# Recurrent heads: the scores' diagonal and first level as one set of products

**Trace summary.** The page is one execution under the profiler, slowest core; times in us unless marked ns, Lnnn a source line. Parts: engine busy times, 40 slices in busy tenths (PEclk is TensorE's granted clock), DMA queues, the critical chain, the costliest instruction groups (busy, mean ns, idle before and its releaser), DMA issues.

```text
span 2785.4 us, 40554 instructions
## 1 busy us (share of the span) xinstructions
PE 2675.6 (96%) x16541; PEld 2553.9 (92%) x16541; DVE 1291.3 (46%) x1503; ACT 647.1 (23%) x949; POOL 995.4 (36%) x413
## 2 busy tenths in 40 slices
PE   8998999999999999999999999968999999999997
PEld 6986599999999999989989899957999999999997
DVE  3986636322222222375666676664452222222226
ACT  4013714110001000153333334442230001000102
POOL 2543352576667666400000000011434434443442
PEclk9998999999999999999999999988999999999998
DMA  3342032233333334231212111202101111111111
GB/s 140 108 89 66 1 114 87 99 144 113 143 121 143 113 145 156 79 124 69 77 63 71 62 62 69 77 32 86 46 31 48 47 43 53 44 46 38 53 46 70
DMA packets 89296, 223.87 MB, mean 80 GB/s; under 512 B 23031, under 2 KB 38584, under 8 KB 89016
## 3 DMA queue, kind: packets, MB, share of 16 engines
q1 hardware_dynamic: 69600, 178.56, 18.3%
q10 hardware_dynamic: 19576, 43.65, 4.3%
HBM read 163.41 MB, written 58.74 MB: 80 GB/s over the span
## 4 chain that ended last, share of the span: by engine, by line
PE 84%; DVE 10%; ACT 3%; issue 2%; POOL 1%; DMA 0%; DVEq 0%; ACTq 0%; SPq 0%; POOLq 0%
PE ps L343 51%; PE ps L352 7%; PE ps L1762 6%; PE ps L1823 4%; PE ps L423 3%; PE ps L456 3%; DVE lev L1889 3%; PE ps L470 2%; ACT lev L2016 2%; DVE ck L1889 1%; PE ps L1094 1%; DVE raw L1889 1%; PE ps L1863 1%; PE ps L1431 1%; DVE cum L1889 1%
## 5 line engine op out<-in xcount | busy, mean ns | idle before, releaser
L259 POOL TENSOR_TENSOR w_hi<-w_raw,ones 128x1024 fp32r<-128x1024 f32 x148 | 362.3, 2448 | 1620.7 <-PE ps L343 664.1
L343 PE MATMUL ps<-a_hi,w_hi 128*128 128x352 f32 x1896 | 613.6, 324 | 7.2 <-POOL w_lo L261 4.6
L343 PE MATMUL ps<-a_hi,w_lo 128*128 128x352 f32 x1896 | 610.6, 322 | 0.0
L343 PE MATMUL ps<-a_lo,w_hi 128*128 128x352 f32 x1896 | 609.1, 321 | 0.0
L261 POOL TENSOR_TENSOR w_lo<-w_raw,w_hi 128x1024 fp32r<-128x1024 f32 x148 | 378.4, 2556 | 11.6
L343 PEld LDWEIGHTS ps<-a_hi,w_hi 128*128 128x128 f32 x1896 | 356.4, 188 | 8.8 <-POOL w_lo L261 4.0
L343 PEld LDWEIGHTS ps<-a_lo,w_hi 128*128 128x128 f32 x1896 | 358.4, 189 | 0.0
L343 PEld LDWEIGHTS ps<-a_hi,w_lo 128*128 128x128 f32 x1896 | 356.4, 188 | 0.0
L716 ACT ACTIVATE sq<-ssq 128x1056 f32<-128x1056 f32 x64 | 69.7, 1089 | 1213.7 <-DVE ssq L681 1213.7
L343 PE MATMUL ps<-h_hi,w_hi 128*128 128x352 f32 x1056 | 342.4, 324 | 0.1
L343 PE MATMUL ps<-h_hi,w_lo 128*128 128x352 f32 x1056 | 339.7, 322 | 0.0
(11 more groups left out here) (298 smaller groups left out, 4351.5 us busy)
## 6 DMA issues: line engine op xcount, KB each, us to landing
w_raw<-w SPq DMA_DIRECT2D x156, 512.0 KB, 3.5
p_raw<-w SPq DMA_DIRECT2D x32, 512.0 KB, 4.4
w_hi_scratch<-p_hi SPq DMA_DIRECT2D x32, 512.0 KB, 2.7
w_lo_scratch<-p_lo SPq DMA_DIRECT2D x32, 512.0 KB, 3.5
w_hi<-w_hi_scratch SPq DMA_DIRECT2D x32, 512.0 KB, 4.0
w_lo<-w_lo_scratch SPq DMA_DIRECT2D x32, 512.0 KB, 4.9
x_scratch<-x ACTq DMA_DIRECT2D x16, 528.0 KB, 3.1
x<-x_scratch ACTq DMA_DIRECT2D x16, 528.0 KB, 7.7
```

What stands on the lines that cost most here:

```text
L259: pool.tensor_tensor(hi, whole, bc(ones[:, 0:P], 1, KC), ALU.mult).then_inc(hi_made, 1)
L343: mm = pe.matmul(tiles[:, t], wt[:, b, w], at_[:, k, cols], start=(n == 0 and i == 0), stop=(n == len(ks) - 1 and i == 2))
```

**Starting point.**

| what | value |
|---|---|
| time, median of 3 runs | 2786.84 us (2778.07 to 2790.39) |
| the profiled execution's span | 2785.4 us |
| TensorE matmul busy | 2675.6 us (96%) |
| VectorE busy | 1291.3 us (46%) |
| ScalarE busy | 647.1 us (23%) |
| chain that ended last | PE 84%, DVE 10%, ACT 3%, issue 2% |
| projection tiles of the heads (L1762) in that chain | 6% of the span |
| level scores (L1823) in that chain | 4% of the span |
| mean granted TensorE clock | 0.978 |

**Computes.**

```python
qf = silu(q); kf = (1 - lb) * sigmoid(-fz)
log_f = logaddexp(log(max(lb, LOG_FLOOR)), log1p(-lb) + log_sigmoid(fz))
b = cumsum(log_f)                                   # within a chunk
decay = exp(where(causal, b[:, None] - b[None], NEG_INF))
scores = einsum('thd,shd,tshd->hts', qf, kf, decay)
o = einsum('hts,shv->thv', scores, v) + einsum('thd,hdv->thv', qf * exp(b), S)
S = exp(b_last) * S + einsum('shd,shv->hdv', kf * exp(b_last - b), v)
```

**Patch.** The diagonal's products and its multiplication by the identity go. Level 1 now has two buffers: keys in `lev[:, 1]` (even rows exp of -ck, that is k; odd rows k divided by that row's decay) and queries in `qdec` (even rows q, odd rows q times that row's decay). Their products hold the diagonal and the first level, and one masked copy per chunk set, whose mask now has the diagonal too and which covers all columns, takes both. `att` is set to zero once, ahead of the heads. The exponents of level 1 need no cumulated sum: `right1` is gone, `left1` is one addition ahead of the scan, and level 2's exponents come behind `score_in1`. `ecum`, which writes `qdec`, waits for `score1`.

```diff
-        V = ["soft_neg", "nlk", "logsig", "gap", "query", "floor", "logf", "cum", "ck", "left1", "right1"]
+        V = ["soft_neg", "nlk", "logsig", "gap", "query", "floor", "logf", "left1", "cum", "ck", "score_in1", "left2", "right2"]
...
-        PE_ORDER = ("g0 vturn g1 g2 g3 diag g4 score1 g5 score2 g6 score3 g7 score4 kturn g8a score5 g8b score6 g9a "
+        PE_ORDER = ("g0 vturn g1 g2 g3 g4 score1 g5 score2 g6 score3 g7 score4 kturn g8a score5 g8b score6 g9a "
...
-            def diag():
-                hv.wait(pe, "query", h)
-                ha.wait(pe, "key", h)
-                ha.wait(pe, "vtok_s", h)
-                for c in range(NC + 1):
-                    w = P if c < NC else NS
-                    cols = slice(c * P, c * P + w)
-                    mm = pe.matmul(chunk_out(5, c, w)[0:w], lev[:, 1, cols], q[:, cols], start=True, stop=True)
-                ht.done(mm, "diag")
-
             def score(l):
                 x_ = lev[:, l % 2]
+                y_ = qdec if l == 1 else x_
+                if l == 1:
+                    ha.wait(pe, "exp_l1", h)
                 hv.wait(pe, f"score_in{l}", h)
...
-                    mm = pe.matmul(chunk_out(PAIR_OF[l], c), x_[:, cols], x_[:, cols], start=True, stop=True)
+                    mm = pe.matmul(chunk_out(PAIR_OF[l], c), x_[:, cols], y_[:, cols], start=True, stop=True)
...
                 def right(ap):
-                    return ap.rearrange("p c (n f t) -> p c n f t", f=2, t=half)[:, :, :, 1]
+                    return ap.rearrange("p c (n f t) -> p c n f t", f=2, t=half)[:, :, :, 1] if l > 1 else ap
...
                 step("logf", TT_, f, f, soft, ALU.add)
+                ha.wait(dve, "key", h)
+                step("left1", TT_, blocks(lev[:, 1], 1, 1), blocks(ck, 1, 1), blocks(f, 1, 1), ALU.add)
                 step("cum", dve.tensor_tensor_scan, cum[:], reset[:], f, 0.0, ALU.mult, ALU.add)
                 step("ck", TT_, ck[:], ck[:], cum[:], ALU.add)
-                diff(1)
...
             def level(l):
+                if l == 1:
+                    ha.wait(dve, "exp_r1", h)
+                    step("score_in1", TT_, blocks(qdec, 1, 1), blocks(qdec, 1, 1), blocks(q, 1, 1), ALU.mult)
+                    diff(2)
+                    return
...
-                if l == 1:
-                    ht.wait(dve, "diag", h)
-                    step("diag", TT_, att[:, 0:NC], chunks_of(5), bc(ident[:], 1, NC), ALU.mult)
-                    step("diag_s", TT_, att[0:NS, NC, 0:NS], ps[0:NS, CHS, 0:NS], ident[0:NS, 0:NS], ALU.mult)
-                if l > 1:
-                    pick(l - 1)
+                pick(l - 1)
...
-            step("key", lev[:, 1], ck[:], ACT.Exp, scale=-1.0)
+            step("key", blocks(lev[:, 1], 1, 0), blocks(ck, 1, 0), ACT.Exp, scale=-1.0)
...
             hv.wait(act, "query", h)
-            hv.wait(act, "cum", h)
-            for l in LEVELS:
+            step("q_even", blocks(qdec, 1, 0), blocks(q, 1, 0), ACT.Copy)
+            hv.wait(act, "logf", h)
+            step("exp_r1", blocks(qdec, 1, 1), blocks(f, 1, 1), ACT.Exp)
+            hv.wait(act, "left1", h)
+            step("exp_l1", blocks(lev[:, 1], 1, 1), blocks(lev[:, 1], 1, 1), ACT.Exp, scale=-1.0)
+            if not following:
+                act_out_half(act, 0)
+            for l in LEVELS[1:]:
...
-                if l == 1:
+                if l == 2:
+                    ht.wait(act, "score1", h)
                     step("ecum", qdec, cum[:], ACT.Exp)
...
-            c(dve.tensor_copy(masks[:], masks_in[:]))
+            c(dve.memset(att[:], 0.0))
+            c.after(); c(dve.tensor_copy(masks[:], masks_in[:]))
...
     for l in range(1, 8):
...
+    out[:, 1] += np.eye(P, dtype=np.float32)
```

More of the change, by code:

```diff
@@ L1703, in build_trunk @@
         reset_in = at("reset_in", [P, T], R1 + 4096)
-        V = ["soft_neg", "nlk", "logsig", "gap", "query", "floor", "logf", "cum", "ck", "left1", "right1"]
+        V = ["soft_neg", "nlk", "logsig", "gap", "query", "floor", "logf", "left1", "cum", "ck", "score_in1", "left2", "right2"]
         for _l in LEVELS:
-            V += ([f"left{_l + 1}", f"right{_l + 1}"] if _l < 7 else []) + [f"score_in{_l}"]
-            if _l == 1:
-                V += ["diag", "diag_s"]
             if _l > 1:
+                V += ([f"left{_l + 1}", f"right{_l + 1}"] if _l < 7 else []) + [f"score_in{_l}"]
                 V += [f"pick{_l - 1}"] + ([f"pick_s{_l - 1}"] if _l - 1 in SAMPLE_LEVELS else [])
@@ L1714, in build_trunk @@
         V += ["o_p", "o_s", "decay_s", "state_s", "scaled_o", "out"]
-        A = ["abs1", "exp1", "ln1", "sig_q", "sig_g", "vtok", "vtok_s", "key", "abs2", "exp2", "ln2"]
-        for _l in LEVELS:
-            A += [f"exp_l{_l}", f"exp_r{_l}"] + {1: ["ecum", "elast", "elast_s"], 3: ["ekd"], 5: ["ktok", "ktok_s"]}.get(_l, [])
+        A = ["abs1", "exp1", "ln1", "sig_q", "sig_g", "vtok", "vtok_s", "key", "abs2", "exp2", "ln2", "q_even", "exp_r1", "exp_l1"]
+        for _l in LEVELS[1:]:
+            A += [f"exp_l{_l}", f"exp_r{_l}"] + {2: ["ecum", "elast", "elast_s"], 3: ["ekd"], 5: ["ktok", "ktok_s"]}.get(_l, [])
         A += ["square_o", "ln_o_p", "ln_o", "rstd_o"]
-        PE_ORDER = ("g0 vturn g1 g2 g3 diag g4 score1 g5 score2 g6 score3 g7 score4 kturn g8a score5 g8b score6 g9a "
+        PE_ORDER = ("g0 vturn g1 g2 g3 g4 score1 g5 score2 g6 score3 g7 score4 kturn g8a score5 g8b score6 g9a "
                     "score7 g9b add0 add1 chunk0 chunk1 add2 chunk2 add3 chunk3 add4 chunk4 add5 chunk5 add6 chunk6 add7 "
@@ L1791, in pe_head @@
             q, v = raw[:, b, 0], raw[:, b, 2]
-            free_of = {1: (ha, "vtok_s"), 2: (hv, "diag_s"), 3: (hv, "pick1"), 4: (hv, "pick3"), 5: (ha, "ktok_s"),
+            free_of = {1: (ha, "vtok_s"), 2: (hv, "score_in2"), 3: (hv, "pick1"), 4: (hv, "pick3"), 5: (ha, "ktok_s"),
                        6: (hv, "pick4"), 7: (hv, "pick5")}
@@ L1822, in score @@
                     cols = slice(c * P, (c + 1) * P)
-                    mm = pe.matmul(chunk_out(PAIR_OF[l], c), x_[:, cols], x_[:, cols], start=True, stop=True)
+                    mm = pe.matmul(chunk_out(PAIR_OF[l], c), x_[:, cols], y_[:, cols], start=True, stop=True)
                 if l in SAMPLE_LEVELS:
-                    hv.wait(pe, "diag_s" if l == 1 else f"pick_s{l - 1}", h)
-                    mm = pe.matmul(ps[0:NS, CHS, 0:NS], x_[:, SEQ:T], x_[:, SEQ:T], start=True, stop=True)
+                    if l > 1:
+                        hv.wait(pe, f"pick_s{l - 1}", h)
+                    mm = pe.matmul(ps[0:NS, CHS, 0:NS], x_[:, SEQ:T], y_[:, SEQ:T], start=True, stop=True)
                 ht.done(mm, f"score{l}")
@@ L1871, in stat @@
                 ht.done(mm, "stat_o")
-            pieces = dict(vturn=vturn, diag=diag, kturn=kturn, sample=sample, stat=stat)
+            pieces = dict(vturn=vturn, kturn=kturn, sample=sample, stat=stat)
             for l in LEVELS:
@@ L1893, in diff @@
                     ht.wait(dve, f"score{l - 2}", h)
-                else:
-                    ht.wait(dve, "diag", h)
                 n = span(l)
@@ L1915, in pick @@
                 if l in SAMPLE_LEVELS:
-                    out = att[0:NS, NC, 0:NS].rearrange("p (n f t) -> p n f t", f=2, t=half)[:, :, 1]
-                    m = masks[0:NS, l, 0:NS].rearrange("p (n f t) -> p n f t", f=2, t=half)[:, :, 1]
-                    src = ps[0:NS, CHS, 0:NS].rearrange("p (n f t) -> p n f t", f=2, t=half)[:, :, 1]
+                    out, m, src = att[0:NS, NC, 0:NS], masks[0:NS, l, 0:NS], ps[0:NS, CHS, 0:NS]
+                    if l > 1:
+                        out, m, src = (ap.rearrange("p (n f t) -> p n f t", f=2, t=half)[:, :, 1] for ap in (out, m, src))
                     hv.wait_last(dve, h)
```

**Estimate beforehand.** The prediction took each head as bound by VectorE's and TensorE's paths meeting at level 1's products, gaining the smaller shortening: 15 us in seven heads plus 2.5 in the last, 17.5 off 2786.84, gives 2769.5 us, within 2758 to 2782.

**After the run.** The kernel now needs 0.72% less time.

The changed kernel takes 2764.16 us (median of 4 runs, 2759.89 to 2768.95) against 2784.72 us for the kernel before in the same comparison. The ratio is 0.9928, with a 95% interval of 0.9914 to 0.9943: faster by 20.6 us, where 17.5 were forecast. In a second comparison, of 7 runs and on one chip with two of the experiments, the ratio was 0.9940 (0.9920 to 0.9961), 17.1 us.

The account below looks back on a forecast made before the run.

Parts of the forecast that it names:

- A head gets shorter only if both paths do, by the smaller gain: VectorE's and TensorE's paths meet at level 1's products; both shrink by about 2.1 us, seven heads give 15 us.
- TensorE's 2.12 us a head: TensorE's own path to level 1's products loses the diagonal's set of products, 2.12 us a head.
- The VectorE path: VectorE's path to level 1's input loses level 1's right exponent and both of level 2, some 2.2 us.
- The last head: No tiles to hide behind: TensorE stood 7.01 us ahead of level 1, so 2.2 to 2.5 us come off directly.
- The masked copy over all columns: First masked copy, doubled to 1024 columns without gaps: 1.4 us, 2.6 at worst, which only the last head would feel.
- the way to the other side: Copies of 2.6 us and `ecum` delay levels; eight heads each lose 3 us, giving 2795; slower by over 0.5%: 0.06.
- the later `ecum`: On ScalarE behind level 1's products, ahead of level 3's exponents; in the slower case it delays the levels by 2.6 us.
- The sum: Seven heads' 15 us plus the last head's 2.5 make 17.5 us off 2786.84, about 2769.5 us.

**Why the prediction was right on the time and wrong on what pays.**

The main cause, outright: the chain of VectorE and ScalarE steps from a head's last projection tile to level 1's products got 2.53 us shorter (23.77 to 21.24 us), and that chain was the longer path before, for TensorE stood idle 0.77 to 1.67 us ahead of those products in each of the first seven heads. At equal granted clock most heads went from 79.5 to 76.9 us. With the nine products put back on TensorE, so that of the two paths only the chain is shorter, the kernel was 16.4 us faster than before, where the whole change gave 17.1 on the same chip. With eight of the nine products taken out of the kernel before, and the chain as it was, it was 10.6 us slower: at equal clock its heads took what they took before (81.1 us at 0.96), but behind the longer wait the clock fell in most of them.

The totals make the chain nearly everything; at equal clock it is less. There the products put back cost some 0.8 us in five heads and some 2 in two, about 8 us, so of 20.5 us an estimated 12 come from the shorter chain alone and 8 only from the two together: once the chain is shorter by the idle time, TensorE's queue is the longer path.

- **"A head gets shorter only if both paths do, by the smaller gain": this step failed.** TensorE's idle time shows that the paths were not level: the other chain was longer, and shortening it paid at once until that idle time was used up. At equal clock the shorter chain alone took 1.7 to 1.9 us of the 2.6 off most heads (79.5 to 77.6 us at 0.98), and 0.1 to 0.7 off the two whose idle time had been only 0.88 and 0.77 us. The prediction had quoted the idle time of the last head and read the other seven as balanced.
- **TensorE's 2.12 us a head, the term the sum was built on:** its size was right and its worth wrong. Alone it only lengthens the idle time. With the chain short it is worth 0.7 to 0.9 us in most heads at equal clock and about 2 in some. In the total on one chip it was 0.6 us, which can't be told from nothing; but the runs with the products put back had a higher mean clock (0.977 to 0.981 against 0.973 to 0.979), and at equal mean clock they were 6 to 13 us longer. TensorE's path lies close behind all the same: with eighteen products put there instead of nine the kernel was 19.6 us above the changed one.
- **The VectorE path, put at 2.2 us:** 2.53 measured. The steps on VectorE were right; the 0.37 us that were missed are ScalarE's exp of the key over half the columns, 1.10 to 0.73 us, in the middle of the chain. With level 2's two exponent steps put back into it, the kernel lost 12 to 16 us, by which of the two comparisons it is held against, and a head 1.5 us at a clock of 0.98.
- **The last head, put at 2.2 to 2.5 us:** 2.3 measured from its last tile to level 1's products, and 3.0 to level 7's (60.95 to 57.99 us).
- **The masked copy over all columns, put at 1.4 us:** 1.31 measured; it replaces a copy of 1.32 us, so the way to the other side, 3 us a head, never opened. Nor did the later `ecum` delay a level in the seven heads: from level 1's to level 2's products it is 6.08 us before and after. In the last head it is 5.92 and 6.41, of which 0.34 are level 1's products themselves (3.41 and 3.75 us).
- **The sum:** 2.6 us in seven heads and 2.3 in the last make 20.5 us, against 20.6 and 17.1 measured in the two comparisons. 17.5 came out near because the smaller of two gains, 2.1, was taken where the larger one, 2.53, paid. That the two lie so close together is luck: the time alone could not have shown that the wrong one was taken.

**What to carry to other kernels.**

Where two engines meet, look at the idle time at the meeting point in every repetition, not only in the one with the largest wait: a steady wait of 0.8 to 1.7 us, small beside a head of 80, says which path is the longer, and that one's steps are the first to remove. Taking work from the engine that waits can lose time: here 10.6 us. To price a change in a loop, compare repetitions at the same granted clock; here a step of 0.02 in a head's clock is 1.6 us, more than half of the 2.6 that the change took off a head.

**What the runs showed of the hardware that was not expected.**

TensorE's clock stood at full level (2.4 GHz) up to the wait ahead of level 1's products and fell to half (1.2 GHz) behind it where that wait had grown. With eight of the diagonal's products left out of the kernel before, the sixteen matmuls of level 1 took 3.5 to 3.8 us behind 3.30 to 3.37 us of idle time, and 2.05 behind 2.50 and 2.85; with level 2's exponents put first in the changed kernel, 2.8 to 3.7 behind 2.54 to 2.73, and 2.05 behind 1.28 and 1.49. So the length of the wait alone does not tell: the clock fell behind 2.54 us in a head of the one kernel and not behind 2.85 in a head of the other. The Trainium skill, in the page "TensorE: Matmul & The Clock Gate", section "What's actually happening", puts it so: "the default state is throttled, and activity releases the throttle". Behind these waits the traces agree, with a granted clock of 1.00 before the wait and 0.66 in the 5 us that hold its end (0.54 in the 3.3 us from its end on), in the head of 3.30 us of idle time.

A second fall follows no such wait. It lies at the end of a head, behind the small products with the states, where TensorE is busy throughout by the records, whose ends are modelled; 0.1 us of idle time, 6 us earlier, is all that they show, and that in both heads below. In the changed kernel, one head without it and one with it, in stretches of 4 us:

```profile
1412.00:1416.00 4.00, 4.00 (x21) 2.73 (x21) 2.72 (x4) 1.09 (x1) 0.00 (x0) 1.00 0.04 10
...
1718.00:1722.00 4.00, 4.00 (x16) 1.98 (x15) 2.55 (x3) 1.05 (x1) 0.00 (x0) 0.76 0.06 16
1722.00:1726.00 4.00, 4.00 (x14) 3.92 (x14) 1.32 (x2) 0.03 (x1) 0.00 (x0) 0.50 0.32 131
```

The four matmuls that add to the sample's state take 1.98 us in the first head and 2.96 in the second, and the tile behind them runs at 0.50. Whether a head has this fall differs between executions of one kernel (in the second execution of the changed kernel the first of the two heads has it too, 3.27 us), and the changed kernel's runs spread over 19 us (2754 to 2773) with mean clocks of 0.973 to 0.979. What decides it was not tried.
